# A hybrid GLA and convolution layer on eight cores: the lower halves of split weights written over their loaded slabs, and a new order within a prefix tile

## The edit

The lower half of a slab is written over the raw slab (`low` is the same memory as `raw`, as fp32r), so `w_lo` is gone; a raw buffer is then filled again only after PE has used the slab. There are 12 raw and 8 `w_hi` buffers in place of 8, 6 and 6. In the prefix each kind of slab has its own ring: 2 raw buffers for `xt`, 3 for `x`, 2 for `row`, 5 for slabs of `w_in`; behind the prefix one ring takes all 12. Loads and splits have a new order, two `xt` slabs are loaded and multiplied early in place of three, and ACT and DVE do their work within a tile in a new order. Half of the first modulation goes from ACT to DVE.

```diff
-EARLY = 3
-SLABS = [("xt", 0), ("xt", 1), ("xt", 2), ("x", 0), ("x", 1)] + PLAN[0] + PLAN[1]
-for _n in range(2, NPRE):
-    SLABS += [("xt", _n + 1)] * (_n + 1 < NPRE) + [("x", _n)] + PLAN[_n]
+EARLY = 2
+SLABS = [("xt", 0), ("xt", 1)] + PLAN[0]
+for _n in range(NPRE):
+    _next = PLAN.get(_n + 1, [])
+    SLABS += _next[:1] + [("x", _n)] + [("xt", _n + 2)] * (_n + 2 < NPRE) + _next[1:]
...
-for _n in range(2, NPRE):
-    STREAM += [("xt", _n + 1), ("x", _n + 1)] * (_n + 1 < NPRE) + (_rows(_n - 1) if _n < 13 else []) + PLAN[_n]
+for _n in range(NPRE):
+    _next = PLAN.get(_n + 1, [])
+    STREAM += ([("x", _n + 1)] * (_n + 1 < NPRE) + _next[:1] + (_rows(_n - 1) if 1 <= _n < 13 else [])
+               + [("xt", _n + 2)] * (_n + 2 < NPRE) + _next[1:])
...
-NR, NS = 8, 6
+NR, NS = 12, 8
+RAW_FOR = {"xt": [0, 1], "x": [2, 3, 4], "early": [5, 6, 7, 8, 9, 10, 11], "row": [5, 6], "own": [7, 8, 9, 10, 11],
+           "after": [5, 6, 0, 1, 7, 8, 9, 10, 11, 2, 3, 4]}
+HI_FOR = {"xt": [0, 1], "x": [2, 3], "own": [4, 5, 6, 7], "after": [0, 1, 4, 5, 6, 7, 2, 3]}
...
-        w_lo = [sb(f"w_lo{i}", [P, 1024], F32R) for i in range(NS)]
+        low = nc.alloc_sbuf_tensor_at("low", [P, NR, 1024], F32R, offset=raw_at)
...
                     else:
-                        sp.wait_ge(*lo_done(SLAB[old]))
+                        sp.wait_ge(*through(old))
...
@@ ScalarE, prefix tile n @@
                 act.wait_ge(sem["t_done"], n + 1)
                 A(a_t[:, :], ps[5][0:LOWRANK + 1, 256:256 + P], ACT.Copy).then_inc(sem["at_ready"], 1)
-                if n and n + 2 < NPRE:
-                    splits(SLAB["xt", n + 2] + 1)
-                if n in (1, 3):
-                    sigmoid(n - 1)
-                    sigmoid(n)
-                    log_exp()
+                if n + 1 < NPRE:
+                    token_stats(n + 1)
...
+                if n + 1 < NPRE:
+                    splits(SLAB[PLAN[n + 1][0]] + 1)
                 act.wait_ge(sem["z_done"], n + 1)
...
-                elif n + 1 < NPRE:
-                    splits(SLAB["x", n + 1] + 1)
+                if n + 1 < NPRE:
+                    splits(SLAB[PLAN[n + 1][-1]] + 1)
                 act.wait_ge(sem["turned_done"], n + 1)
...
-                if n + 1 < NPRE:
-                    splits(SLAB[PLAN[n + 1][-1]] + 1)
-                if 1 <= n and n + 2 < NPRE:
-                    token_stats(n + 2)
...
@@ VectorE, prefix tile n @@
-                if 2 <= n and n + 1 < NPRE:
+                if n + 1 < NPRE:
                     raw_keys(n + 1)
+                    splits(SLAB[PLAN[n + 1][0]])
+                    splits(SLAB[PLAN[n + 1][0]] + 1)
                 if n >= 2:
                     taps(10 * (n - 2) + 5)
                 log_decays(n)
...
+                splits(SLAB["xt", n + 2] + 1 if n + 2 < NPRE else SLAB["x", n] + 1)
                 if 1 <= n < 13:
                     middle_added(n - 1)
-                if 1 <= n and n + 1 < NPRE:
-                    splits(SLAB["x", n + 1] + 1)
+                if n >= 2:
+                    taps(10 * (n - 2) + 7)
...
+                if n + 1 < NPRE:
+                    splits(SLAB[PLAN[n + 1][-1]] + 1)
+                if n >= 2:
+                    taps(10 * (n - 2) + 9)
                 keys(n)
                 if n >= 2:
-                    taps(10 * (n - 2) + 7)
+                    taps(10 * (n - 1))
                 keys_lo(n)
-                if n + 1 < NPRE:
-                    splits(SLAB[PLAN[n + 1][-1]] + 1)
...
```

More of the change, by code:

```diff
@@ L97, in _rows @@
     return [("row", 2 * KD + 2 * j), ("row", 2 * KD + 2 * j + 1)]
-STREAM = [("row", k) for k in range(KD)] + [("xt", 0), ("xt", 1), ("xt", 2), ("x", 0)] + [("row", KD + k) for k in range(KD)]
-STREAM += [("x", 1), ("ug", 0), ("x", 2), ("ug", 1)] + PLAN[1][:1] + _rows(0) + PLAN[1][1:]
-for _n in range(2, NPRE):
-    STREAM += [("xt", _n + 1), ("x", _n + 1)] * (_n + 1 < NPRE) + (_rows(_n - 1) if _n < 13 else []) + PLAN[_n]
+STREAM = [("row", k) for k in range(KD)] + [("xt", 0), ("xt", 1), ("x", 0)] + [("row", KD + k) for k in range(KD)]
+STREAM += PLAN[0]
+for _n in range(NPRE):
+    _next = PLAN.get(_n + 1, [])
+    STREAM += ([("x", _n + 1)] * (_n + 1 < NPRE) + _next[:1] + (_rows(_n - 1) if 1 <= _n < 13 else [])
+               + [("xt", _n + 2)] * (_n + 2 < NPRE) + _next[1:])
+NPE = len(STREAM)
 STREAM += [("pw", 0), ("vv", 0), ("vv", 1), ("vv", 2), ("vv", 3)] + SLABS[NPS + 1:SLAB["down", 0]]
@@ L109, with _placed @@
 ENTRY = {n: e for e, n in enumerate(STREAM)}
-NR, NS = 8, 6
[L112 to L124, removed]
+NR, NS = 12, 8
+RAW_FOR = {"xt": [0, 1], "x": [2, 3, 4], "early": [5, 6, 7, 8, 9, 10, 11], "row": [5, 6], "own": [7, 8, 9, 10, 11],
+           "after": [5, 6, 0, 1, 7, 8, 9, 10, 11, 2, 3, 4]}
+HI_FOR = {"xt": [0, 1], "x": [2, 3], "own": [4, 5, 6, 7], "after": [0, 1, 4, 5, 6, 7, 2, 3]}
+def _placed(names, pools, before):
+    taken, at = {}, []
+    for i, (kind, k) in enumerate(names):
+        pool = ("after" if i >= before else kind if kind in ("xt", "x") else
+                ("early" if k < 2 * KD else "row") if kind == "row" else "own")
+        n = taken.get(pool, 0)
+        at.append(pools[pool][n % len(pools[pool])])
+        taken[pool] = n + 1
+    last = [max((j for j in range(i) if at[j] == at[i]), default=None) for i in range(len(names))]
+    return at, last
+RAW, RAW_BEFORE = _placed(STREAM, RAW_FOR, NPE)
+SLOT, BEFORE = _placed(SLABS, HI_FOR, NPS)
 BY_VECTOR = 6
@@ L145 @@
         HI[_s], LO[_s] = "act", "dve"
-BANKS = [(("kk", 0), 4), (("ownsq", 0), 7), (("kk", 1), 6), (("kk", 2), 7)]
+BANKS = [(("kk", 0), 4), (("ownsq", 0), 7), (("kk", 1), 0)]
 _turn = [6]
@@ L158 @@
 _two_banks(*PLAN[0])
[L159 to L162, removed]
+for _n in range(1, NPRE):
     if _n + 1 < NPRE:
@@ L192 @@
     "row_done row_out row_turned mod_sum scale1_ready halo_scale wk_hi_done wk_lo_done bias_done bias_ready "
-    "sqw_done msw_done lnw_done rstdw hx_done h_mod h_halo h_hi h_lo "
+    "sqw_done msw_done lnw_done rstdw hx_done h_mod h_mod_odd h_halo h_hi h_lo "
     "hi_pool hi_act lo_dve lo_pool "
@@ L218, in build @@
         h_lo = sb("h_lo", [P, KD, W], F32R)
-        raw = [sb(f"raw{i}", [P, 1024]) for i in range(NR)]
+        raw_at = -(-nc.sbuf_base // 32) * 32
+        raw = sb("raw", [P, NR, 1024])
+        low = nc.alloc_sbuf_tensor_at("low", [P, NR, 1024], F32R, offset=raw_at)
         w_hi = [sb(f"w_hi{i}", [P, 1024], F32R) for i in range(NS)]
-        w_lo = [sb(f"w_lo{i}", [P, 1024], F32R) for i in range(NS)]
         wk_hi = sb("wk_hi", [P, KD, NKA], F32R)
@@ L311, in arrived, with low_of @@
             e = ENTRY[name]
-            return raw_in[e % NR], 16 * (e // NR + 1)
+            return raw_in[RAW[e]], 16 * sum(RAW[i] == RAW[e] for i in range(e + 1))
         def raw_of(name):
-            return raw[ENTRY[name] % NR]
+            return raw[:, RAW[ENTRY[name]], :]
+        def low_of(name):
+            return low[:, RAW[ENTRY[name]], :]
         def hi_done(s):
@@ L359, in _ @@
                     load(wk.rearrange("p k n -> p (k n)"), a["wk"], "wk_in")
-                if e >= NR:
-                    old = STREAM[e - NR]
+                if RAW_BEFORE[e] is not None:
+                    old = STREAM[RAW_BEFORE[e]]
                     if old[0] == "row":
@@ L372, in _ @@
                 row = {"q": i, "k": 2 + i, "v": 4 + i, "vv": 4 + i, "g": 8 + i, "uv": 12 + i, "ug": 16 + i, "val": HT + i}.get(kind, i)
-                sp.dma_start(raw[e % NR][:, 0:n], a[src][row]).then_inc(raw_in[e % NR], 16)
+                sp.dma_start(raw[:, RAW[e], 0:n], a[src][row]).then_inc(raw_in[RAW[e]], 16)
                 if name == ("xt", 1):
@@ L378, in _ @@
                     load(alpha[:, :], a["alpha"], "alpha_in")
-                if name == ("ug", 0):
+                if name == ("uv", 1):
                     load(const[:, C_CEN:], a["const"][:, C_CEN:], "const_in")
@@ L393, in parts @@
                 n = WIDTH.get(SLABS[s][0], 1024)
-                return raw_of(SLABS[s])[:, 0:n], w_hi[SLOT[s]][:, 0:n], w_lo[SLOT[s]][:, 0:n]
+                return raw_of(SLABS[s])[:, 0:n], w_hi[SLOT[s]][:, 0:n], low_of(SLABS[s])[:, 0:n]
             def round_hi(s):
@@ L426, in _ @@
             for k in range(KD):
-                pool.wait_ge(sem["h_mod"], k + 1)
+                pool.wait_ge(sem["h_mod_odd" if k % 2 else "h_mod"], k // 2 + 1)
                 pool.wait_ge(sem["h_halo"], 1)
@@ L494, in split_slab @@
                 return (w_hi[SLOT[s]][:, :].rearrange("p (k n) -> p k n", n=P),
-                        w_lo[SLOT[s]][:, :].rearrange("p (k n) -> p k n", n=P))
+                        low_of(SLABS[s]).rearrange("p (k n) -> p k n", n=P))
             def project(name, cols, K=KD, xs=None, ready=None):
@@ L501, in project @@
                 pe.wait_ge(*lo_done(s))
-                pe.wait_ge(*free_bank(name))
+                if LAST[name]:
+                    pe.wait_ge(*free_bank(name))
```

(91 more changed lines are left out.)

2 lines of the change are left out of this document (removed).

## The program it belongs to

```python
mod = silu(c) @ ada_w + ada_b                 # six vectors of 1024: sh1, sc1, gt1, sh2, sc2, gt2
h = modulate(rms_norm(x, norm1_g), sh1, sc1)
q, k, v, g_out, a_lr, u = split(h @ w_in)
log_a = log_sigmoid(a_lr @ w_alpha + b_alpha) / 16
o = gla_chunked(q, k, v, log_a)               # S_t = diag(exp(log_a_t)) S_{t-1} + k_t^T v_t,  o_t = q_t S_t
o = rms_norm(o, gla_norm_g) * silu(g_out)
u = causal_depthwise_conv(u_val * sigmoid(u_gate), conf_dw_w)     # 31 taps
u = silu(group_norm_tokenwise(u)) @ conf_pw_w + conf_pw_b
x = x + gt1 * (concatenate([o, u]) @ w_out)
h = modulate(rms_norm(x, norm2_g), sh2, sc2)
z_gate, z_val = split(causal_depthwise_conv(h @ w_up, ffn_dw_w))  # 3 taps
x = x + gt2 * ((silu(z_gate) * z_val) @ w_down)
return rms_norm(x, final_g)
```

## Baseline

| | before |
|---|---|
| median of 3 runs | 620.32 us |
| profiled execution, its own time | 619.61 us |
| its span, slowest core (all cores) | 617.4 us (605.6 to 617.4) |
| mean granted TensorE clock of the dies | 0.900 and 0.905 |
| PE busy, share of the span | 81% |
| DVE busy | 64% |
| ACT busy | 42% |
| GpSimd (POOL) busy | 24% |
| HBM read | 95.65 MB |
| of the chain that ended last: PE, DMA, ACT, DVE | 59%, 14%, 13%, 9% |

### Its profile

How to read it: one execution, slowest core, us unless ns; L and a number is a source line. 1 busy time by engine, 2 the same in 40 slices (tenths; PEclk the granted TensorE clock), 3 DMA queues, 4 the chain that set the end, 5 groups by cost and what they waited for, 6 DMA issues and landing times.

```text
span 617.4 us, 9587 instructions; the slowest of 8 cores (605.6 to 617.4 us)
## 1 busy us (share of the span) xinstructions
PE 502.2 (81%) x3766; PEld 460.1 (75%) x3766; DVE 395.1 (64%) x652; ACT 259.5 (42%) x470; POOL 145.6 (24%) x112
## 2 busy tenths in 40 slices
PE   2396377697796959578889788869999999999994
PEld 0084376587686849467679688768999999999993
DVE  0242422668546864666487566689888888888865
ACT  1344342464334552463252872343434443344434
POOL 0002001000000011011001123434445445654412
PEclk9998769597987888688798888969999999999998
DMA  8989303354512542245150533514885555565201
GB/s 207 331 277 267 126 0 99 141 205 170 205 70 106 200 172 102 102 170 205 49 208 17 205 137 114 190 38 143 299 291 189 183 193 168 176 205 175 100 1 68
DMA packets 27997, 97.31 MB, mean 158 GB/s; under 512 B 3361, under 2 KB 4658, under 8 KB 27698
## 3 DMA queue, kind: packets, MB, share of 16 engines
q1 hardware_dynamic: 27954, 96.71, 45.8%
HBM read 95.65 MB, written 1.05 MB: 157 GB/s over the span
## 4 chain that ended last, share of the span: by engine, by line
PE 59%; DMA 14%; ACT 13%; DVE 9%; issue 3%; SPq 1%; DVEq 0%; ACTq 0%
PE ps L489 17%; PE ps L491 15%; PE ps L490 15%; DMA raw<-in_win 8%; ACT w_hi L854 5%; DVE w_lo L1129 4%; DMA resid<-in_xw 3%; PE ps L517 3%; PE ps L584 2%; ACT squared L875 2%; DMA raw<-in_rows 2%; PE ps L656 1%; PE ps L664 1%; PE ps L733 1%; SPq L373 1%
## 5 line engine op out<-in xcount | busy, mean ns | idle before, releaser
L1129 DVE TENSOR_TENSOR w_lo<-raw,w_hi 128x1024 fp32r<-128x1024 f32 (+1 forms) x100 | 162.6, 1647 | 58.6 <-ACT w_hi L854 58.1
L489 PE MATMUL ps<-h_hi,w_hi 128*128 128x258 f32 (+1 forms) x584 | 174.5, 299 | 23.4 <-DVE h_lo L1492 8.3
L490 PE MATMUL ps<-h_lo,w_hi 128*128 128x258 f32 (+1 forms) x584 | 170.5, 292 | 0.0
L491 PE MATMUL ps<-h_hi,w_lo 128*128 128x258 f32 (+1 forms) x584 | 170.5, 292 | 0.0
L489 PEld LDWEIGHTS ps<-h_hi,w_hi 128*128 128x128 f32 x584 | 115.0, 197 | 30.2 <-issue 20.6
L854 ACT ACTIVATE w_hi<-raw 128x1024 fp32r<-128x1024 f32 (+1 forms) x105 | 106.3, 1032 | 61.2 <-PE ps L491 31.8
L491 PEld LDWEIGHTS ps<-h_hi,w_lo 128*128 128x128 f32 x584 | 115.5, 198 | 0.0
L490 PEld LDWEIGHTS ps<-h_lo,w_hi 128*128 128x128 f32 x584 | 115.3, 197 | 0.1
L406 POOL TENSOR_TENSOR w_lo<-raw,w_hi 128x1024 fp32r<-128x1024 f32 x27 | 71.4, 2645 | 124.4 <-ACT w_hi L854 124.4
L489 PE MATMUL ps<-km_hi,w_hi 128*128 128x256 f32 x288 | 92.5, 321 | 1.8 <-DVE w_lo L1129 1.3
L490 PE MATMUL ps<-km_lo,w_hi 128*128 128x256 f32 x288 | 89.8, 312 | 0.0
(11 more groups left out here) (187 smaller groups left out, 622.4 us busy)
## 6 DMA issues: line engine op xcount, KB each, us to landing
raw<-in_rows SPq DMA_DIRECT2D x48, 512.0 KB, 7.6
raw<-in_wup SPq DMA_DIRECT2D x44, 512.0 KB, 4.9
raw<-in_win SPq DMA_DIRECT2D x24, 512.0 KB, 4.7
raw<-in_wdown SPq DMA_DIRECT2D x22, 512.0 KB, 4.3
raw<-in_xt SPq DMA_DIRECT2D x14, 512.0 KB, 6.2
raw<-in_xp SPq DMA_DIRECT2D x14, 512.0 KB, 7.0
raw<-in_wout SPq DMA_DIRECT2D x8, 512.0 KB, 5.8
resid<-in_xw SPq DMA_DIRECT2D x1, 1152.0 KB, 20.1
```

What stands on the lines that cost most here:

```text
L489: mm(dst, wh, xh, start=start, stop=False)
L490: mm(dst, wh, xl, start=False, stop=False)
L491: return mm(dst, wl, xh, start=False, stop=stop)
L1129: V.tensor_tensor(w_lo[SLOT[s]][:, 0:n], raw_of(SLABS[s])[:, 0:n], w_hi[SLOT[s]][:, 0:n].bitcast(F32), ALU.subtract).then_inc(sem["lo_dve" ...
```

## A guess before measuring

The prediction took the prefix loop to be bound by a DMA buffer ring that runs once through every tile. 36 us from the loop and 2 us from the opening gave 620 - 38 = 582 us, 8 times in 10 between 558 and 606.

## Measured

Change in run time: -13.3%.

The changed kernel takes 538.18 us (median of 4 runs, 534.94 to 548.02) against 620.10 us before: a ratio of 0.867, with a 95% interval of 0.860 to 0.874. Executions in which the cores of one die ran at a lower granted clock and took some per cent longer count in the medians, but neither in the ratios nor in the single time given for the kernel with the new buffers alone.

A forecast was written before the change was run, and what follows sets the result against it.

The forecast's parts named there:

- the floor of 17.5 us for a tile: Prefix loop: tiles would take some 17.5 us in place of 20, so 14 x 2.6 = 36 us go.
- the sum: Prefix loop: at most 12 tiles x 6.1 = 74 us could leave the path; 36 us were counted as gained.
- one load's split, issue and landing: Prefix loop, each tile's chain for a w_in slab: 1.24 us split, 0.33 us issue, 4.57 us landing.
- own rings and loads a tile ahead: Prefix loop: a raw ring per kind and issue about a tile ahead take 6.1 us off the path in 12 tiles.
- The bound on TensorE: Prefix loop: TensorE's own work is some 15 us a tile at the granted clock of 0.82, 215 us busy.
- The bound on VectorE: Prefix loop: VectorE's own work is 171 / 14 = 12.2 us in a tile.
- The opening and the channel mixer: Outside the prefix loop: the opening may give 2 us more; the channel mixer should stay as it is.
- The rival for a slower time: Prefix loop: queue blocks behind a held slab, early splits delay the scan; 2 us a tile, some 648 us; slower 0.07.

## Looking back

### Why the prediction was wrong

The direction was right, the size was not: 582 us forecast, 538.18 measured. The main cause of the 82 us is that both the waits for slabs and the work on them (ScalarE's rounding and token statistics) left the path to TensorE's next step in each tile. It takes the buffers and loads that have the slabs there in time, and the places in ScalarE's and VectorE's programs that put this work behind what TensorE waits for. In the chain of waits of the prefix loop, landings and issues of slabs went from 60 us to none, and ScalarE's roundings and squares from 35 us to some 2. With only three places of the old order put back in the changed kernel (the split of the slab two tiles on ahead of the decays' logs, with up to two slabs more than the old kernel split there; the last split of a tile behind the keys; the token statistics ahead of the copy that TensorE waits for) the kernel took 583.5 us: 45 of the 82 us. With those three places moved in the old kernel alone it took 639.3 us, and with the new buffers alone its prefix loop took 270.0 us against 269.1.

**The step that failed: the floor of 17.5 us for a tile, which cut the sum from 74 to 36 us.** The prediction put one load's split, issue and landing, 6.1 us, on the path of 12 tiles. The chain of the loop before bears the landings and issues out: ten landings of w_in of 51.7 us, one of `wa` of 4.4 us and issues of 4.1 us, and none after. Then it halved the sum for what was to stay, at 17.5 us a tile, though its own bounds were 12.2 us for VectorE and some 15 us for TensorE; no row gave the 17.5 us. The measured tile is 13.9 us. What it took to stay was the chain through ScalarE and VectorE with the slabs' work on it: it had no term for ScalarE's roundings and squares, which were 35 us of the chain before and left it. VectorE's splits did not leave it as the sum had it (some 19 us of the chain before, 16 after), and VectorE's part grew from 29 to 47 us in all. So that the uncut 74 us come near the measured 80 us of the loop is in part luck.

**Also wrong: that own rings and loads a tile ahead are enough to take the 6.1 us off the path.** With new buffers and new loads in the old order the loop fell by 23 us only, to 245.8 us. The landings of w_in left the chain, but five landings of another kind of slab, `xt`, 44.0 us in all, took their place, since the old program split that slab ahead of a copy that TensorE waited for. Three moves in the order then took 32 us more, and no landing was left in the chain; the rest of the new order took 24 us. In the new order, a late load costs little: with the loads of w_in held back until the tile had begun, the kernel took 547.8 us and its loop 14 us more.

**The bound on TensorE was taken at the old clock.** "Some 15 us at this clock" counted 215 us of busy time as fixed. In the loop TensorE's busy time fell from 207.5 to 177.3 us for nearly the same matmuls as the granted clock went from 0.82 to 0.98: 30 of the 80 us. A matmul of the state product over 256 columns took 0.21 us in the chain of before, and 0.12 us where the clock rose again within the same product (start us, us, what):

```profile
195.50 0.21 PE ps L489
195.71 0.21 PE ps L490
195.92 0.12 PE ps L491
196.04 0.12 PE ps L489
```

The Trainium skill, TensorE: Matmul & The Clock Gate, section "Wait — 56ns, not 53.3ns?", puts back-to-back matmuls at their columns over 1.2 GHz at the lower level; for 256 columns that is an estimate of 0.213 us, and the rows agree. Whether the clock is a cause of its own is not settled. With 144 matmuls of zeros put into the waits of the old kernel the clock of the loop rose to 0.90 and the time stayed at 621.6 us (ratio 1.002), but 10.8 us of these matmuls stood in the chain themselves, which may hide a gain of that size. Nor do the waits alone explain the clock: with new buffers, new loads and the three moves, TensorE idled for 22.3 us of a loop of 213.3 us, and the clock was still 0.86.

**The bound on VectorE held.** 12.2 us in a tile was the estimate; it is busy for 161.2 us in the loop of 189.1 us now, 11.5 us in each of 14 tiles, and is the nearest engine to its limit beside TensorE (177.3 us). The tile now takes 13.9 us, close to both, which the floor of 17.5 us missed.

**The opening and the channel mixer came out near the forecast.** 2 us forecast for the opening, 3.0 measured on the slowest cores (62.8 to 59.8 us; 59.9 to 66.4 us over the eight cores before, 54.5 to 59.8 us after). The reasons given, one early slab less and half of the modulation on VectorE, were not tried one by one; behind the loop nothing was forecast and 1.0 us measured (285.5 to 284.5 us).

**The rival for a slower time did not come, but both of its halves show in other kernels.** It had the queue block in order behind a held slab, and splits ahead of the decays delay the scan. The first fits the kernel with the new buffers alone: its chain has 79.0 us of landings of w_in against 51.7, and its loop gained nothing. Something like the second shows with the three moves on the old loads, where ScalarE waits 83.6 us for slabs of w_in ahead of the turned scan's exponential and the loop grows by 18 us.

**What stays open.** The 24 us of the loop that the rest of the order brings were not divided, and the openings of 71 to 75 us of the kernels with new buffers but the old opening were not explained. What the clock is worth by itself, and what lowers it where TensorE hardly waits, is open too.

### What to carry to other kernels

Where engines run their programs in order, ask of each wait in the chain not only when the data could come sooner, but what stands behind the wait in that engine's program: work for a later tile goes behind the step that another engine waits for. Prefetch and order are to be changed together: here new buffers and loads alone took 23 us off the loop, three moves of the order alone cost 18 us, and only both took it from 269 to 189 us. When the landings in a chain are added up as what can be gained, add the work behind them on the same engine too, and take a floor from rows. And where the granted clock is below 1, TensorE's busy time is no floor; in this loop it fell by 30 us.

### What the runs showed of the hardware

The same 512 KB took a different time to land in the two kernels, and not in one direction: the median for an `xt` slab went from 6.2 us before to 8.4 us after, for a slab of w_in from 4.7 to 6.6 us, and for an `x` slab down from 7.0 to 5.5 us. What makes the difference was not tried. After the change these landings are not among ScalarE's seven longest waits in the loop.

Matmuls of zeros in the waits of the old kernel raised the granted clock of the loop from 0.82 to 0.90 and made TensorE's other work some 19 us shorter, with no gain in time (ratio 1.002).
